# Differential attention: the two probability sets subtracted before the transposes, and a new order of staging around them

## The edit

The two units of a differential head are now handled together. Their two probability sets are both made, and DVE merges them (`merge`: first set plus second set times -lambda times the ratio of their row sums) into one set, which is transposed once and multiplied by the values once. The row division, the squares and their sum come behind (`head_normalised`). The scores of these heads go to three banks by turns, and the second set of each head lies in other tiles (`probs`, `staged`); biases of two heads are held, one for each head. The scores of the first head have projection products between them, each waiting only for the copy that frees its bank. The output norm's root is taken as exp(-0.5 ln) instead of by a square root and a reciprocal, so ACT stays with one table. Half of the last MoBA projection, which filled the first MoBA unit, is done ahead, and that unit has no filling work. GpSimd makes the low parts of four weight chunks at other places between its queries, and the odd layer's fillings are reordered.

```diff
+def score_at(g, b):
+    return 8 * (g // 2) + 2 * b + g % 2 if g < MOBA else 4 * g + b
+
+def turn_at(g):
+    return g // 2 if g < MOBA else g - HEADS
...
+HEAD_SCORES = (0, 1, 3)
...
+            def attend_heads():
...
+                for b in range(NB):
+                    for u in range(2):
+                        n = score_at(u, b)
+                        if n < 3:
+                            pe.wait_ge(sem("ev_read"), 8 + (1, 2, 4)[n])
+                        scores(u, b)
+                        if u == 1:
+                            head_fill(b)
+                for h in range(HEADS):
+                    for b in range(NB):
+                        transposes(2 * h, b)
+                        for u in range(2):
+                            if h < HEADS - 1:
+                                scores(2 * h + 2 + u, b)
+                                head_fill(4 + 8 * h + 2 * b + u)
+                            else:
+                                if u == 0:
+                                    scores(MOBA, b)
+                                moba_product(7, 2 * b + u)
+                        if b:
+                            values(2 * h, b - 1)
+                    values(2 * h, NB - 1)
...
             def fill(g, b):
-                if g < 7:
-                    moba_product(g, 2 * b)
-                    moba_product(g, 2 * b + 1)
-                elif g < 9:
-                    moba_product(7, 4 * (g - 7) + b)
-                elif g == 9:
+                if g == MOBA:
+                    return
+                if g == 9:
...
-            pe.wait_ge(sem("ov_read"), 8)
...
-            attend(DIL, len(UNITS))
+            attend(DIL, len(UNITS), ("ov_read", 4))
...
-            for g in range(2, DIL):
+            for g in range(4, DIL):
                 query(g)
-                if g in (4, 6, 8, 10):
-                    low(0, BASE["mq"] + g // 2, g // 2 % 2)
-                    pool.wait_ge(low_ready, PIECES * (BASE["mq"] + g // 2 + 1))
+                if 7 <= g <= 9 or g == 11:
+                    n = min(g - 5, 5)
+                    low(0, BASE["mq"] + n, n % 2)
+                    pool.wait_ge(low_ready, PIECES * (BASE["mq"] + n + 1))
...
-                if g in (22, 24):
-                    low(0, BASE["mla"] + g // 2 - 9, g // 2 % 2 ^ 1)
-                    pool.wait_ge(low_ready, PIECES * (BASE["mla"] + g // 2 - 8))
+                if g in (23, 25):
+                    n = (g - 19) // 2
+                    low(0, BASE["mla"] + n, n % 2)
+                    pool.wait_ge(low_ready, PIECES * (BASE["mla"] + n + 1))
...
+                act.activation(dss, dss, ACT.Exp, scale=-0.5).then_inc(sem("diff_scale"), 1)
...
+            def merge(h, b):
+
+                dve.wait_ge(sem("p_ready"), score_at(2 * h + 1, b) + 1)
+                rd2, ratio = head_rd[:, h % 2, :, b:b + 1], head_ratio[:, b:b + 1]
+                step(dve.reciprocal(rd2, rs[:, :, b:b + 1]))
+                step(dve.scalar_tensor_tensor(ratio, rs[:, 0, b:b + 1], nlam, rd2[:, 1, :], ALU.mult, ALU.mult))
+                dve.scalar_tensor_tensor(probs(2 * h, b), probs(2 * h + 1, b), ratio, probs(2 * h, b), ALU.mult,
+                                         ALU.add).then_inc(sem("p_merged"), 1)
+
+            def head_normalised(h):
+
+                dve.wait_ge(sem("pv_done"), 4 * h + 4)
+                y, w = yt[:, :, (4 + h) * P:(5 + h) * P], blocks(tmpa[:, 1, :])
+                dve.tensor_tensor(y, blocks(bank[6][:, :]), head_rd[:, h % 2, 0, :].unsqueeze(2).to_broadcast([P, NB, P]),
+                                  ALU.mult).then_inc(sem("y_read"), 1)
+                dve.wait_ge(sem("y_read"), h + 1)
+                step(dve.tensor_tensor(w, y, y, ALU.mult))
+                dve.tensor_reduce(dss[:, :, h:h + 1], w, AX.X, ALU.add).then_inc(sem("diff_squares"), 1)
...
+            def attend_heads():
+
+                for b in range(NB):
+                    for u in range(2):
+                        shifted(u, b)
+                    if b:
+                        merge(0, b - 1)
+                for h in range(HEADS):
+                    for b in range(NB):
+                        if b % 2:
+                            copy_odd(2 * h, b)
+                        if h < HEADS - 1:
+                            for u in range(2):
+                                shifted(2 * h + 2 + u, b)
+                        else:
+                            shifted(MOBA, b)
+                        if b == 0:
+                            merge(h, 3)
+                        elif h < HEADS - 1:
+                            merge(h + 1, b - 1)
...
+                    head_normalised(h)
```

More of the change, by code:

```diff
@@ L68 @@
 MOBA, DIL, MLA = 8, 16, 24
+HEADS = MOBA // 2
+def score_at(g, b):
+    return 8 * (g // 2) + 2 * b + g % 2 if g < MOBA else 4 * g + b
+def turn_at(g):
+    return g // 2 if g < MOBA else g - HEADS
 SPARE = {}
 for _use in ([("mq", t) for t in range(8)] + [("eturn", t) for t in range(4)] + [("eout", t) for t in range(6)]
-             + [("rot", 0), ("uq", 4), ("uq", 5), ("rot", 1), ("rot", 2)] + [("uq", j) for j in range(4)]
+             + [("rot", 0), ("uq", 4), ("uq", 5), ("uq", 0), ("rot", 1), ("uq", 1), ("rot", 2), ("uq", 2), ("uq", 3)]
              + [("uk", j) for j in range(4)] + [("uv", b) for b in range(4)]
@@ L78 @@
 SCORES = ((0, 0), (1, 0), (0, P), (3, 0))
+HEAD_SCORES = (0, 1, 3)
+SLOTS = [("rot", 0)] + [("uq", 4)] * 2 + [("uq", 5)] * 2 + [("uq", 0)] * 2 + [("rot", 1)] + [("uq", 1)] * 2
+SLOTS += [("rot", 2)] + [("uq", 2)] * 2 + [("uq", 3)] * 2 + [("uk", j) for j in range(4)]
+SLOTS += [("uv", b) for b in range(4)] + [(None, 0)] * 9
 TURN_BANK = (3, 0, 1, 6)
@@ L199, in program @@
     nlam = small[:, 40:41]
+    head_rd = small[:, 48:64].rearrange("p (h u q) -> p h u q", h=2, u=2)
+    head_ratio = small[:, 64:68]
     decay8 = small[:, 48:56]
@@ L274, in spare_free, with score_bank, probs, staged @@
                 eng.wait_ge(spare_read(use), SPARE[use] // 2 + 1)
+        def score_bank(g, b):
+            if g < MOBA:
+                return bank[HEAD_SCORES[score_at(g, b) % 3]][:, 0:(b + 1) * P]
+            return bank[SCORES[b][0]][:, SCORES[b][1]:SCORES[b][1] + (b + 1) * P]
+        def probs(g, b):
+            n = (b + 1) * P
+            if g < MOBA and g % 2:
+                return (rope[:, 1, 3 * P:4 * P], gs[:, 0, 0:n], rope[:, 1, 0:n], rope[:, 0, :])[b]
+            return tq[:, b, 0:n]
+        def staged(g):
+            if g < MOBA and g // 2 % 2:
+                return yt[:, g % 2, 0:S]
+            return qs[:, g % 2, :]
+        def bias(g):
+            return (g // 2 % 2, g // 4) if g < MOBA else (g % 2, (g - MOBA) // 2 + 2)
         def cut(k, n):
@@ L536, in scores @@
                         pe.wait_ge(sem("rope_staged"), g - MLA + 1)
-                read = (4 * g - 1, 4 * g - 2, 4 * g + 1, 4 * g)[b]
+                if g < MOBA:
+                    read = score_at(g, b) - 2
+                elif g == MOBA:
+                    read = (4 * g - 1, 4 * g, 4 * g + 1, 4 * g)[b]
+                else:
+                    read = (4 * g - 1, 4 * g - 2, 4 * g + 1, 4 * g)[b]
                 if read > 0:
                     pe.wait_ge(sem("s_read"), read)
-                target = bank[SCORES[b][0]][:, SCORES[b][1]:SCORES[b][1] + n]
+                target = score_bank(g, b)
                 if kind == "mla":
@@ L548, in scores @@
                     k = {"moba": 4, "diff": 12, "dil": 4}[kind] + m
-                    last = pe.matmul(target, qs[:, u, q], qk[:, k, 0:n], start=True, stop=True)
+                    last = pe.matmul(target, staged(g)[:, q], qk[:, k, 0:n], start=True, stop=True)
                 last.then_inc(sem("s_ready"), 1)
             def transposes(g, b):
-                pe.wait_ge(sem("p_ready"), 4 * g + b + 1)
-                if 2 * g + b // 2:
-                    pe.wait_ge(sem("pt_odd" if b % 2 else "pt_even"), 2 * g + b // 2)
+                v = turn_at(g)
+                if g < MOBA:
+                    pe.wait_ge(sem("p_merged"), 4 * v + b + 1)
+                else:
+                    pe.wait_ge(sem("p_ready"), 4 * g + b + 1)
+                if 2 * v + b // 2:
+                    pe.wait_ge(sem("pt_odd" if b % 2 else "pt_even"), 2 * v + b // 2)
                 for k in range(b + 1):
@@ L563, in values @@
                 kind, m, u = UNITS[g]
-                pe.wait_ge(sem("pt_odd" if b % 2 else "pt_even"), 2 * g + b // 2 + 1)
-                if b == 0 and g:
-                    pe.wait_ge(sem("y_read"), g)
+                v = turn_at(g)
+                pe.wait_ge(sem("pt_odd" if b % 2 else "pt_even"), 2 * v + b // 2 + 1)
+                if b == 0 and v:
+                    pe.wait_ge(sem("y_read"), v)
                 dh, c = {"moba": (64, m * P + 64 * u), "dil": (64, m * P + 64 * u), "diff": (P, m * P + 4 * P),
@@ L572, in values, with head_fill, attend @@
                 last.then_inc(sem("pv_done"), 1)
```

(147 more changed lines are left out.)

45 lines of the change are left out of this document (20 added, 25 removed).

## The program it belongs to

```python
def diff_attention(q, k, v, lam, subln_g, lam_init, bias_table):
    ...
        s = jnp.einsum('bhcqd,bhckd->bhcqk', qb, k).astype(jnp.float32) * scale
        s = jnp.where(dist >= 0, s + bias[None, :, None], NEG)
        p = jax.nn.softmax(s, axis=-1)
        a = (p[:, :, 0] - lam * p[:, :, 1]).astype(v.dtype)
        return jnp.einsum('bhqk,bhkd->bhqd', a, v)
    ...
    return rmsnorm(o, subln_g) * (1.0 - lam_init)
```

## The kernel as it stood

| | |
|---|---|
| median of 3 runs | 2271.77 us (2270.34 to 2274.99) |
| profiled execution, its own time | 2271.39 us |
| its span in the trace | 2269.5 us |
| TensorE busy | 2223.1 us (98%) |
| VectorE busy | 849.3 us (37%) |
| ScalarE busy | 815.7 us (36%) |
| GpSimd busy | 1009.8 us (44%) |
| even layer's attention, first to last transpose of differential units | about 1099 to 1194 us |
| odd layer's attention, last value product | about 1868 us |

### Its profile

How to read it: one execution, slowest core, us unless ns; L and a number is a source line. 1 busy time by engine, 2 the same in 40 slices (tenths; PEclk the granted TensorE clock), 3 DMA queues, 4 the chain that set the end, 5 groups by cost and what they waited for, 6 DMA issues and landing times.

```text
span 2269.5 us, 27723 instructions
## 1 busy us (share of the span) xinstructions
PE 2223.1 (98%) x10226; PEld 1816.5 (80%) x10226; DVE 849.3 (37%) x1308; ACT 815.7 (36%) x1105; POOL 1009.8 (44%) x850
## 2 busy tenths in 40 slices
PE   8999999999999999999998999999999999999998
PEld 6777878888888888888776888888887778888887
DVE  6424666632441111221354543332224446333212
ACT  4235665422342222221343443332223534333321
POOL 5432144654544444555331344445555224444553
PEclk9999999999999999999999999999999999999999
DMA  5221122322222222233221132223233112222222
GB/s 177 83 75 59 53 77 91 109 96 103 102 93 92 92 94 87 96 112 102 70 84 43 56 111 92 92 81 102 96 120 107 48 43 83 100 104 92 82 98 80
DMA packets 34312, 202.95 MB, mean 89 GB/s; under 512 B 3964, under 2 KB 6268, under 8 KB 15804
## 3 DMA queue, kind: packets, MB, share of 16 engines
q1 hardware_dynamic: 31532, 192.94, 24.9%
q0 software_dynamic: 2704, 8.97, 1.3%
HBM read 199.74 MB, written 2.15 MB: 89 GB/s over the span
## 4 chain that ended last, share of the span: by engine, by line
PE 92%; issue 3%; DVE 2%; POOL 1%; DMA 1%; ACT 1%; DVEq 0%; SPq 0%; POOLq 0%; PEldq 0%; ACTq 0%
PE bank L340 28%; PE bank L342 28%; PE bank L341 28%; PE bank L570 2%; PE bank L549 2%; PE bank L822 1%; POOL w_low L1012 1%; PE bank L558 1%; PE bank L810 1%; PE bank L836 1%; DVE pool_a L2031 1%; PE bank L768 0%; DMA bias<-distance_table 0%; PE bank L722 0%; PE bank L882 0%
## 5 line engine op out<-in xcount | busy, mean ns | idle before, releaser
L1012 POOL TENSOR_TENSOR w_low<-raw,w_high 128x512 fp32r<-128x512 f32 (+2 forms) x768 | 956.8, 1277 | 1143.1 <-ACT w_high L1132 1015.8
L340 PE MATMUL bank<-x_low,w_high 128*128 128x512 f32 x1728 | 687.0, 398 | 11.0 <-DVE x_low L1837 9.6
L342 PE MATMUL bank<-x_high,w_low 128*128 128x512 f32 x1728 | 674.0, 390 | 0.0
L341 PE MATMUL bank<-x_high,w_high 128*128 128x512 f32 x1728 | 673.7, 390 | 0.0
L1132 ACT ACTIVATE w_high<-raw 128x2048 fp32r<-128x2048 f32 (+1 forms) x184 | 329.2, 1789 | 562.0 <-PE bank L342 562.0
L340 PEld LDWEIGHTS bank<-x_low,w_high 128*128 128x128 f32 x1728 | 325.3, 188 | 84.6 <-issue 13.7
L341 PEld LDWEIGHTS bank<-x_high,w_high 128*128 128x128 f32 x1728 | 325.3, 188 | 71.3 <-issue 4.1
L342 PEld LDWEIGHTS bank<-x_high,w_low 128*128 128x128 f32 x1728 | 325.0, 188 | 68.5
L340 PE MATMUL bank<-act_low,w_high 128*128 128x512 f32 (+1 forms) x550 | 209.4, 381 | 0.0
L341 PE MATMUL bank<-act_high,w_high 128*128 128x512 f32 (+1 forms) x550 | 209.3, 381 | 0.0
L342 PE MATMUL bank<-act_high,w_low 128*128 128x512 f32 (+1 forms) x550 | 209.3, 380 | 0.0
(11 more groups left out here) (261 smaller groups left out, 2727.0 us busy)
## 6 DMA issues: line engine op xcount, KB each, us to landing
raw<-wmain SPq DMA_DIRECT2D x144, 1024.0 KB, 4.9
raw<-wdown SPq DMA_DIRECT2D x48, 704.0 KB, 4.1
bias<-distance_table POOLq DMA_DIRECT2D x28, 256.0 KB, 3.6
raw<-wmain SPq DMA_DIRECT2D x4, 512.0 KB, 8.8
x_residual<-x SPq DMA_DIRECT2D x4, 512.0 KB, 7.7
out<-qk SPq DMA_DIRECT2D x8, 256.0 KB, 2.2
matrices<-mats SPq DMA_DIRECT2D x1, 512.0 KB, 11.8
r_blocks<-rg POOLq DMA_DIRECT2D x1, 512.0 KB, 6.7
```

The source lines that it names most:

```text
L340: pe.matmul(target, sh, ml, start=start and k == 0, stop=False)
L341: pe.matmul(target, sh, mh, start=False, stop=False)
L342: last = pe.matmul(target, sl, mh, start=False, stop=stop and k == n - 1)
L1012: pool.tensor_tensor(wl[:, c, part], raw[:, c, part], wh[:, c, part].bitcast(F32), ALU.subtract).then_inc(low_ready, 1)
```

## Forecast, written ahead of the run

TensorE was taken to bound the kernel where the change acts, in the differential heads. The terms -13 - 10 - 4 - 4 - 2 + 7 = -26 us gave 2246 us, between 2236 and 2259 us.

## Measured

Run time went down by 1.7%.

The changed kernel took 2233.03 us (median of 4 runs, 2232.07 to 2234.40) beside 2271.69 us before: a ratio of 0.9834, 95% interval 0.9822 to 0.9846. The profiled execution took 2233.52 us by its own time, 2231.7 us in the trace.

The account below looks back on a forecast made before the run.

Parts of the forecast that it names:

- The sum of -26 us: Whole kernel: -13 removed work, -10 waits, -4 clock, -4 odd layer, -2 starts, +7 new stalls.
- The removed transposes and products: Four differential heads: one of two turned sets and value products goes, 3.3 us a unit, 13 us for four.
- The waits of 3.12 and 7.42 us: TensorE behind ScalarE's table change at the MoBA border, and behind GpSimd's late query; most of 10.5 us goes.
- some 4 us by the clock: After the 7.42 us wait, granted clock is 0.83 of full speed over 30 us; some 4 us come back.
- a changed table: At the border from differential to MoBA heads, a table was changed where TensorE stood 3.12 us behind ScalarE.
- The odd layer: Odd layer, 1800 to 1820 us, shows a granted clock of 0.83 as well; about 4 us saved.
- one stretch of 20 us: Odd layer, 1800 to 1820 us: granted clock 0.83, the ground given for about 4 us.
- New stalls: 5 us in the first MoBA unit, without filling work and with VectorE's last norm there; 2 us in the heads.
- the feared case of VectorE setting the pace: Heads: merges and three score banks cost 8 us more per head, ending near 2278 us; slower had chance 0.03.
- The starts: Where scores no longer wait for all of the value tiles: 1 to 2 us each saved, -2 in the sum.

## Review

### Why the prediction was wrong

The forecast was 2246 us, between 2236 and 2259; the kernel came out at 2233.03 us. The direction held, and so did the mechanism of the removed work and of the waits; the new stalls did not come, and the odd layer gave over twice what was forecast. The sum of -26 us was 13 us short. (Units are counted from 0: 8 and 10 are the first and third MoBA units, 22 is a dilated unit and 24 the first MLA unit of the odd layer.)

The main cause of the 38.7 us is that TensorE, busy 98% of the time before, got two things: 13 us less work, and the end of waits and half-clock stretches that engines working in order had caused. The larger part is the second: 22 us in units 8, 10, 22 and 24. With GpSimd's low parts of three weight chunks moved behind the next query and its bias, and nothing else changed, the kernel before took 2253.75 instead of 2271.11 us, 17.4 us less. With every transpose and value product of the heads done twice, the changed kernel took 2244.93 us, and its heads' stage 80.63 instead of 67.24 us.

- *The removed transposes and products, -13 us*: right. A head went from 22.05 to 18.72 us, 3.33 us each, and doubling them brought 13.4 us back into that stage.
- *The waits of 3.12 and 7.42 us at the border to the MoBA heads, and some 4 us by the clock, -14 us together*: right in mechanism and nearly in size. Unit 10 gave 9.2 us (18.95 to 9.73). Unit 8 gave 3.4 us, new stalls and 2.8 us of filling work that was moved away already taken off (13.13 to 7.00). The forecast named a changed table behind the 3.12 us; that was the smaller part. Before, ScalarE stood 2.85 us for VectorE's sums ahead of the copy that TensorE needed, and the load behind them took 1.28 us more; another load was hidden under the sums. In the changed kernel either thing alone brought a wait: with two table loads put back behind the unit's first copy (1.28 us each) TensorE waited 2.89 us there; with ScalarE's norm steps put ahead of the unit's first copy, and no load, 2.00 us. The Trainium skill, page "ScalarE: Activation LUTs", section "Table sets: the hidden batching unit", says that one set holds both logarithm and exponential; the trace agrees: the logarithm at 1173.60 us and the exponential at 1173.92 us have no load between them.
- *The odd layer, about -4 us*: mis-sized by more than half. Units 22 and 24 gave 6.2 and 3.4 us. The forecast pointed at one stretch of 20 us with its granted clock of 0.83 and gave no working for the 4 us. That stretch holds one long wait, of 3.26 us in unit 22, and part of that unit ran at half the rate after it. The bracket names VectorE, but VectorE stood 3.79 us for a bias whose transfer GpSimd had issued late, behind a chunk. The same came once more two units later: VectorE stood 3.54 us for a bias, and TensorE 1.05, 0.33 and 1.47 us, waits that are gone in the changed kernel. With GpSimd's two chunks put back, both units lost it again (5.3 and 3.3 us).
- *New stalls, +7 us (5 at the first MoBA unit without filling work, 2 in the heads)*: this was the step that failed most. In the heads TensorE was busy for 67.24 of 67.24 us: VectorE's merges raised its share to 46.12 of 67.24 us, and the score banks were always read in time, so the feared case of VectorE setting the pace did not come either. In unit 8 TensorE stood 1.0 us (0.82 and 0.18), in unit 9 2.2 us, as before (2.1 us). The forecast counted 5 us there because VectorE has the last head's norm beside scores and copies; but VectorE made that norm from 1170.82 to 1172.96 us, and TensorE had transposes and scores to do until 1172.40 us.
- *The starts, where scores no longer wait for all value tiles, 1 to 2 us each*: not measured alone. Of the 37.8 us between the two traces about 2.5 remain for all that is not named so far. Unit 17, the second dilated one, gave 1.5 us (9.75 to 8.29), and behind the last unit's begin 1.1 us were lost (410.71 to 411.77), so by difference about 2 us are left for both starts. Unit 17's gain does not come from GpSimd's order, as it kept 9.74 us with that alone; what made it was not tested.

With 1 us in place of 7 for the stalls, and 9.7 in place of 4 for the odd layer, the same sum gives -38 us.

What stays open: the even layer's part of GpSimd's order is redundant in the changed kernel. With GpSimd's order put back in both layers and ScalarE's earlier weight copy kept, unit 10 took 8.32 us and no wait for GpSimd came; with the order and ScalarE's copy of the even layer both put back the wait of 7.42 us returned. Either mend would have done. The odd layer's has no such double: putting it back cost 8.7 us in units 22 and 24.

### What to carry to other kernels

Where one engine is busy 98% of the time, its few waits are still worth more than they show: follow each back past the engine named to the first in-order engine that stood at something else, and look for the same pattern in every stage. Then move the late work behind the urgent one in that engine's program; three numbers were worth 17.4 us here, more than a change of the algorithm's work worth 13 us. Before charging new stalls to an engine with a longer work list, count only what lies ahead of the next thing that the bounding engine needs, less what that engine still has to do meanwhile.

### What the runs showed of the hardware

A short wait of TensorE may cost more than itself, and how much differs from run to run. After 2.89 us idle (two table loads put back), 14 records that take 1.50 us elsewhere (1195.92 to 1197.42 us in the changed kernel) took 3.04 us (1178.81 to 1181.85 us): 0.217 against 0.107 us each, half the rate, the lower of the two levels, 1.2 and 2.4 GHz. The Trainium skill, page "TensorE: Matmul & The Clock Gate", section "Part 1: The HAM clock gate (the "warmup" mystery)", says that the clock has these two states only; the rates agree. But the same idle time of 1.9 us at the end of unit 9, the second MoBA unit, was followed by a granted clock of 0.82 and a unit of 9.73 us in the changed kernel, and by 1.00 and 8.32 us in the run with GpSimd's order put back. TensorE did the same 52 records in both and waited in neither, so these 1.4 us go with the clock; why it fell in the one and not in the other is not shown.
